# A hybrid decoder layer on eight cores: the hidden state rounded to bf16 before its transposes

**Profile.** One profiled execution on the slowest core, in us unless ns is written; L12 is line 12 of the kernel. 1 busy time (PEld: TensorE's weight loads), 2 busy tenths in 40 slices (PEclk: granted clock), 3 DMA queues, 4 the chain that ended last, 5 costly groups with the idle time before them and its releaser, 6 DMA issues.

```text
span 2291.0 us, 26799 instructions; the slowest of 8 cores (2278.6 to 2291.0 us)
## 1 busy us (share of the span) xinstructions
PE 1672.9 (73%) x8472; PEld 789.1 (34%) x8472; DVE 1061.7 (46%) x1783; ACT 443.1 (19%) x759; POOL 395.6 (17%) x359
## 2 busy tenths in 40 slices
PE   1513578778797878869687777978788696878895
PEld 0201333333343423334233333433333343433342
DVE  2412544545545364543645354453645436454533
ACT  0201213310132102320033101321123201331110
POOL 0434200211112110220103111121102201121101
PEclk9666799879998889979898898988999798988997
DMA  9999131114311241103411142112511044111543
GB/s 204 138 101 108 20 129 46 60 31 164 105 44 36 83 165 60 43 27 122 150 48 60 38 161 95 44 42 76 176 57 47 24 132 148 46 51 51 166 137 112
DMA packets 115977, 203.06 MB, mean 89 GB/s; under 512 B 53595, under 2 KB 59627, under 8 KB 115841
## 3 DMA queue, kind: packets, MB, share of 16 engines
q1 hardware_dynamic: 57924, 161.47, 22.0%
q0 software_dynamic: 57920, 39.89, 11.8%
HBM read 207.65 MB, written 34.08 MB: 106 GB/s over the span
## 4 chain that ended last, share of the span: by engine, by line
PE 57%; DVE 14%; DMA 11%; issue 10%; POOL 5%; SPq 1%; DVEq 1%; ACT 1%; POOLq 0%; ACTq 0%
PE PB L279 38%; PE PB L572 13%; DMA wgu_s<-w_ffn_gate 4%; PE PB L288 3%; DMA WGU<-wgu_s 3%; DVE H L825 3%; DMA wd_s<-w_ffn_down 2%; POOL LSP L1124 2%; POOL PT L1166 2%; DMA BTOK<-b_in 1%; DVE SGF L1078 1%; DMA out<-H 1%; DVE VG L1010 1%; DVE HT L907 1%; POOL PT L1169 1%
## 5 line engine op out<-in xcount | busy, mean ns | idle before, releaser
L279 PE MATMUL PB<-HT,WGU 128*128 128x512 bf16 x2816 | 724.9, 419 | 90.4 <-DMA WGU<-wgu_s 82.9
L279 PEld LDWEIGHTS PB<-HT,WGU 128*128 128x128 bf16 x2816 | 295.9, 107 | 493.3 <-issue 239.8
L572 PE MATMUL PB<-WD,AT 128*128 128x512 bf16 x1408 | 313.7, 379 | 1.4 <-DMA WD<-wd_s 1.1
L1078 DVE SCALAR_TENSOR_TENSOR SGF<-SGF,PB 128x512 f32<-128x512 f32 x176 | 120.6, 685 | 348.4 <-ACT SGF L790 348.4
L790 ACT ACTIVATE SGF<-PB 128x512 f32<-128x512 f32 x176 | 105.1, 597 | 770.1 <-PE PB L279 715.6
L572 PEld LDWEIGHTS PB<-WD,AT 128*128 128x128 bf16 x1408 | 135.3, 98 | 168.1 <-issue 17.5
L449 PE MATMUL PB<-VS,PT 128*128 128x65 bf16 x256 | 37.0, 214 | 207.6 <-POOL PT L1169 142.0
L288 PE MATMUL PB<-IDENT,H 128*128 128x128 f32 x512 | 82.4, 315 | 124.8 <-DVE H L825 120.6
L1166 POOL TENSOR_TENSOR PT<-PT,MCUR 128x512 bf16<-128x512 bf16 x64 | 83.9, 1311 | 442.3 <-ACT PT L722 442.3
L279 PE MATMUL PB<-HT,W_IN 128*128 128x512 bf16 (+1 forms) x640 | 147.5, 383 | 12.9 <-DVE HT L907 12.9
L1083 DVE SCALAR_TENSOR_TENSOR AT<-SGF,PB 128x512 bf16<-128x512 f32 x176 | 120.9, 687 | 65.6 <-PE PB L279 55.0
(11 more groups left out here) (135 smaller groups left out, 1810.4 us busy)
## 6 DMA issues: line engine op xcount, KB each, us to landing
WGU<-wgu_s SPq DMA_DIRECT2D x176, 512.0 KB, 3.2
WD<-wd_s SPq DMA_DIRECT2D x176, 256.0 KB, 2.6
H<-x SPq DMA_DIRECT2D x32, 512.0 KB, 4.0
out<-H POOLq DMA_DIRECT2D x32, 512.0 KB, 3.3
wgu_s<-w_ffn_gate POOLq DMA_DIRECT2D x22, 256.0 KB, 20.7
wgu_s<-w_ffn_up POOLq DMA_DIRECT2D x22, 256.0 KB, 20.9
wd_s<-w_ffn_down POOLq DMA_DIRECT2D x22, 256.0 KB, 18.5
W_IN<-w_in POOLq DMA_DIRECT2D x1, 4640.0 KB, 42.5
```

What stands on the lines that cost most here:

```text
L279: i = pe.matmul(out_ap, lhsT=l, rhs=r, start=(idx == 0), stop=(idx == n - 1))
L572: i = pe.matmul(PB[4 + j][:, :], lhsT=AT[:, fc, j * 128:(j + 1) * 128], rhs=WD[n % 3][:, sub, :], start=(fc == 0), stop=(fc == NFC - 1))
L1078: dve.scalar_tensor_tensor(out=SGF[:], in0=SGF[:], scalar=1.0, in1=PB[pg][:, :], op0=ALU.add, op1=ALU.mult).then_inc(sgx, 1)
```

**Old kernel.**

| measure | before |
| --- | --- |
| time, median of 3 runs | 2299.12 us (2297.66 to 2492.09) |
| profiled execution, its own time | 2293.14 us |
| its span, slowest core (range of the cores) | 2291.0 us (2278.6 to 2291.0) |
| TensorE busy, matmuls | 1672.9 us, 73% of the span |
| VectorE busy | 1061.7 us, 46% |
| ScalarE busy | 443.1 us, 19% |
| GpSimd busy | 395.6 us, 17% |
| mean granted clock of TensorE, core 3 | 0.869 of full speed |
| the chain that ended last, by engine | PE 57%, DVE 14%, DMA 11%, issue 10%, POOL 5%, ACT 1% |

**Computes.**

```python
h = layer_norm(concat([meta, x]), ln_in_g, ln_in_b)
mix = hybrid_mixer(h, w_in, b_in, w_gate_lr2, b_gate_lr2, sinks, gla_norm_g, w_out)
                               # 8 heads of window attention beside 4 of gated linear attention
h = layer_norm(ALPHA * h + mix, ln1_g, ln1_b)
ffn = (silu(h @ w_gate) * (h @ w_up)) @ w_down           # d_ff = 2816
h = layer_norm(ALPHA * h + ffn, ln2_g, ln2_b)
return h[:, N_META:]
```

**Modification.** The f32 transposes of a tile wrote two PSUM banks, four pieces in each, and ScalarE copied one bank and VectorE the other to bf16. Now ScalarE first rounds the whole tile of h to bf16 into OTOK, TensorE transposes the 8 bf16 pieces into one bank seen as bf16, and ScalarE alone copies that bank. VectorE's copies are gone; new waits guard OTOK between its three users. Tile j of a block uses bank j. The core of the diff:

```diff
-            def transposes(src, banks, done, n, frees):
-                for half in range(2):
-                    pb = banks[half]
-                    bank(pb)
-                    for k in range(4):
-                        kk = half * 4 + k
-                        i = pe.transpose(out=PB[pb][:, k * 128:(k + 1) * 128], in_=src[:, kk * 128:(kk + 1) * 128],
-                                         identity=IDENT[:])
-                    i.then_inc(done, 1)
-                    free[pb] = ((frees[half], n + 1),)
+            def transposes(pb, rounded, done, n, copied):
+
+                pe.wait_ge(rounded, n + 1)
+                bank(pb)
+                for kk in range(8):
+                    i = pe.transpose(out=PBH[pb][:, kk * 128:(kk + 1) * 128], in_=OTOK[:, kk * 128:(kk + 1) * 128], identity=IDB[:])
+                i.then_inc(done, 1)
+                free[pb] = ((copied, n + 1),)
...
 # TensorE, ln_head and h_transposes
-                    pe.wait_ge(ln_b["i"], T + 1)
-                    transposes(H[b % 2][:, j, :], (0, 1) if j % 2 == 0 else (2, 3), tr0, T, (ht0a, ht0d))
+                    transposes(j, hb0, tr0, T, ht0)
...
-                    pe.wait_ge(ln_b["o"], T + 1)
-                    transposes(H[b % 2][:, j, :], (0, 1) if j % 2 == 0 else (2, 3), tr1, T, (ht1a, ht1d))
+                    transposes(j, hb1, tr1, T, ht1)
...
 # ScalarE, ln_head
-                    act.wait_ge(tr0, 2 * T + 1)
+                    act.wait_ge(tr0, T + 1)
                     if j == 0 and b > 0:
                         act.wait_ge(p_r, 4 * b)
-                    act.activation(out=HT0[:, 0:4, j * 128:(j + 1) * 128], in_=PB[0 if j % 2 == 0 else 2][:].rearrange("p (k t) -> p k t", k=4),
-                                   func=AF.Copy).then_inc(ht0a, 1)
-                for j in range(4):
+                    act.activation(out=HT0[:, :, j * 128:(j + 1) * 128], in_=PBH[j][:, :].rearrange("p (k t) -> p k t", k=8),
+                                   func=AF.Copy).then_inc(ht0, 1)
+                for j in range(4):
+                    T = 4 * b + j
                     if j > 0:
                         copy(j - 1)
-                    yield
+                    elif b > 0:
+                        act.wait_ge(p_t, 4 * b)
+                    yield
+                    act.wait_ge(ln_b["i"], T + 1)
+                    act.activation(out=OTOK[:], in_=H[b % 2][:, j, :], func=AF.Copy).then_inc(hb0, 1)
                     yield
...
 # ScalarE, h_copies
-                    act.wait_ge(tr1, 2 * T + 1)
+                    act.wait_ge(ln_b["o"], T + 1)
+                    if j == 0:
+                        act.wait_ge(p_t, T + 4)
+                    act.activation(out=OTOK[:], in_=H[b % 2][:, j, :], func=AF.Copy).then_inc(hb1, 1)
+                    act.wait_ge(tr1, T + 1)
                     if j == 0 and b > 0:
                         act.wait_ge(p_u, NFC * b)
-                    act.activation(out=HT1[:, 0:4, j * 128:(j + 1) * 128], in_=PB[0 if j % 2 == 0 else 2][:].rearrange("p (k t) -> p k t", k=4),
-                                   func=AF.Copy).then_inc(ht1a, 1)
+                    act.activation(out=HT1[:, :, j * 128:(j + 1) * 128], in_=PBH[j][:, :].rearrange("p (k t) -> p k t", k=8),
+                                   func=AF.Copy).then_inc(ht1, 1)
...
 # VectorE, ln_head: the copies of HT0 go (h_copies, for HT1, goes as a whole)
-                def copy(j):
+                for j in range(4):
                     T = 4 * b + j
-                    dve.wait_ge(tr0, 2 * T + 2)
-                    if j == 0 and b > 0:
-                        dve.wait_ge(p_r, 4 * b)
-                    dve.tensor_copy(out=HT0[:, 4:8, j * 128:(j + 1) * 128],
-                                    in_=PB[1 if j % 2 == 0 else 3][:].rearrange("p (k t) -> p k t", k=4)).then_inc(ht0d, 1)
-                for j in range(4):
-                    T = 4 * b + j
-                    if j > 0:
-                        copy(j - 1)
                     dve.wait_ge(x_ld[j], 16 * (b + 1))
...
 # VectorE, normalised
+                if k == 0 and j == 0:
+                    dve.wait_ge(tr0, 4 * b + 4)
                 if k == 0 and T > 0:
                     dve.wait_ge(p_t, T)
```

More of the change, by code:

```diff
@@ L240, in build @@
         mt_tr, mt_ht, mt_v, mt_k, mt_kmt, mt_vm = (sem(n) for n in ("mt_tr", "mt_ht", "mt_v", "mt_k", "mt_kmt", "mt_vm"))
-        tr0, tr1, ht0a, ht0d, ht1a, ht1d = (sem(n) for n in ("tr0", "tr1", "ht0a", "ht0d", "ht1a", "ht1d"))
+        hb0, hb1, tr0, tr1, ht0, ht1 = (sem(n) for n in ("hb0", "hb1", "tr0", "tr1", "ht0", "ht1"))
         (p_q, q_a, q_d, p_k, k_a, k_d, p_vs, vs_rdy, kprev, vprev, p_sc, p_sp, p_sm, e_c, e_p, e_m, m_c, m_p, p_pv,
@@ L358, in projections @@
             def projections(b):
-                pe.wait_ge(ht0a, 4 * b + 4)
-                pe.wait_ge(ht0d, 4 * b + 4)
+                pe.wait_ge(ht0, 4 * b + 4)
                 bank(0)
@@ L551, in ffn @@
                     if fc == 0:
-                        pe.wait_ge(ht1a, 4 * b + 4)
-                        pe.wait_ge(ht1d, 4 * b + 4)
+                        pe.wait_ge(ht1, 4 * b + 4)
                     pe.wait_ge(wgu_ld[n % 2], 16 * (n // 2 + 1))
@@ L920, in ln_head @@
                     yield
-                copy(3)
                 yield
@@ L1060, in mixer @@
                 yield from tiles(b)
-            def h_copies(b):
-                for j in range(4):
[L1064 to L1069, removed]
-                    yield
             def ffn(b):
@@ L1089, in ffn @@
                     if hf == 0:
-                        dve.wait_ge(tr1, 8 * b + 8)
+                        dve.wait_ge(hb1, 4 * b + 4)
                     for j in range(4):
@@ L1110, in vector @@
             meta_head()
-            period(turns(True, False, False), none(), none(), none(), mixer(0), h_copies(0))
+            period(turns(True, False, False), none(), none(), none(), mixer(0), none())
             for b in range(nblk):
@@ L1114, in vector @@
                 period(turns(nx, b > 0, True), ffn(b), last_ln(b - 1) if b > 0 else none(), none(),
-                       mixer(b + 1) if nx else none(), h_copies(b + 1) if nx else none())
+                       mixer(b + 1) if nx else none(), none())
             for _ in last_ln(nblk - 1):
```

**Forecast.** The prediction took TensorE to set the pace in the down projection and VectorE in the head, where TensorE waits. Its terms, -12 + 11 - 10 = -11 us, gave about 2287 us, range 2268 to 2305.

**Outcome.** New time over old: 0.994, so faster.

The changed kernel took 2286.64 us in the median (2284.82 us at the lowest) against 2300.76 us before: a ratio of 0.994, 95% interval 0.9918 to 0.9963, so about 14 us or 0.6% faster (9 to 19 us by the interval). One run of the four of each kernel took 8% longer (2463.55 and 2492.09 us; in the first of these, one die had a lower granted clock); the ratios leave out all such runs, the medians don't.

What follows compares the result with a forecast made beforehand.

Steps and rivals of the forecast that it cites:

- shorter transposes in the down projection: Down projection: eight bf16 transposes take 0.45 us against 0.87, saving 0.42 us in each of 28 tiles, 12 us less.
- a longer chain in the head: Head: ScalarE's rounding adds 1.26 us per tile, partly offset by shorter transposes and VectorE's dropped casts; 11 us more.
- a wait gone ahead of the projections: Before the projections: about 1.5 us of TensorE's 1.65 us wait for VectorE's last cast goes, 10 us less in seven blocks.
- The first block: First block's head: VectorE's wait for transposes goes, but DMA engines are 90% busy through 229 us, so nothing was counted.

**Why the prediction was right.**

The forecast was 11 us less, about 2287 us; the kernel took 14 us less, 2286.64 us. Each of the forecast's three terms (shorter transposes in the down projection, a longer chain in the head, a wait gone ahead of the projections) had the right sign and about the right size. They came to 9 us less together, where 11 were forecast; an effect that the forecast left out brought 7 more, and the first gate groups took 2 back. That the time was hit within 1 us is luck: the change was 3 us larger than the sum, the 2299.12 us of the kernel before less 11 are 2288, and the interval of the ratio is 10 us wide.

**Down projection: 12 us less were forecast, 12.5 us measured.** TensorE is the limit in this stage, so what its transposes save is gained: eight of them take 0.44 us of its time in bf16 (the forecast read 0.45) and 0.87 us in f32, four times a block, and the stage went from 42.26 to 40.48 us a block, 12.5 us in seven. With f32 transposes put back there, and ScalarE still doing all copies, the stage took 42.21 us again and the kernel 9 us more (14 us in the mean span of its profile). This is the largest part of the gain, and it isn't VectorE's relief from its casts. The Trainium skill, "TensorE: Matmul & The Clock Gate", section "Wait — 56ns, not 53.3ns?", gives 55.6 ns from start to start for back-to-back matmuls of 128 columns at the full clock; the trace agrees for transposes, with 0.44 us for eight in bf16.

**Head: 11 us more were forecast, 1.70 us a block or 12 us in seven measured.** In the head, where the next block's tiles are normalised between gate and up groups, ScalarE's rounding stands between VectorE's scaling and the transposes and put 1.15 us there (from 0.22 to 1.37 us; 1.26 was estimated). In return 0.60 us of cast left VectorE's chain for three tiles in four, and the transposes gave 0.37 to 0.55 us. That made up for most of it. What the sum did not price is the clock of the gate and up groups. Behind each of the three later tiles the group is 0.2 to 0.3 us slower, as TensorE idles longer and the granted clock in it fell from 0.72 to 0.66. Behind the first tile it is 0.9 us slower, but the group ahead of that tile gained as much (4.60 to 3.75 us, granted 0.67 to 0.85), so there the low clock only moved. Some 0.9 us a block in all were left out, and the 1.15 us had been put 0.11 too high for each of four tiles: that 1.6 us a block were forecast and 1.70 measured owes something to luck. With the rounding done twice the kernel took 47 us more, and TensorE waited 1.15 us longer for each tile, so the pass is on the path in full. The Trainium skill, "ScalarE: Activation LUTs", section "What ACT_TABLE_LOAD costs", gives an ACTIVATE with immediate operands 186 ns and 0.833 ns a column, an estimated 1.04 us for 1024 columns; the trace has 1.06 us.

**Wait ahead of the projections: 10 us less were forecast, 1.26 us a block or 9 us measured.** Before, the input projections waited 1.65 us for VectorE's last cast, which stood behind AT (the product of gate and up) and so behind the up group; the forecast let 1.5 us of it go. ScalarE copies right after its tanh, while the up group still runs, and the wait is gone. With the last half tile copied by VectorE again, the wait came back at 1.30 us a block.

**Left out: 0.94 us a block, 6.6 us in seven, behind the projections.** The stages there do the same work in both kernels, but fewer of their groups run at the low clock in the changed one (0.94 of full speed against 0.87 in the first tile's V group, the matmuls that project V of its linear attention; 0.78 against 0.71 in gate and up group 16, counted from 0). With the last half tile back on VectorE, and with it the wait ahead of the projections, they took 1.89 us a block more, and the kernel 21 us more than changed. So in this kernel that wait costs more than its length; the forecast counted the length alone. How much more is not settled: the 0.94 us that the change brought are half of what putting the wait back cost, and with the rounding done twice the V group fell to 0.82 without any such wait, so something besides that wait moves this clock too. Against it went 0.26 us a block in the first gate groups, hardly clear of the spread between cores. All four kernels of the experiments show it as well (0.28 to 0.34 us), and what they share with the changed kernel is that ScalarE alone copies HT1, the transposed input of the feed-forward part; by which way that would cost time is open.

**The first block: nothing was forecast and next to nothing came**, with its gate groups starting at 282.4 us instead of 283.1. VectorE's freed time in that head hardly brought the start of the gate groups forward. The forecast put this down to the weight casts on the DMA engines; no run tested that.

Main cause of the outcome: bf16 transposes take 12.5 us from the down projection, where TensorE is the limit; the wait that ScalarE's copy removed ahead of the projections gives 9 us, and some 7 us more come at a higher clock behind it, at least in part by the same wait; the rounding on the head's chain takes 12 us back, and the first gate groups 2 us. That leaves 14 us, 0.6% of the time, where 39 us of VectorE's work had gone.

**What to carry to other kernels.**

A cast ahead of a transpose pays where TensorE is the limit and the engine that casts can run ahead; where the transpose waits for fresh data, the cast's whole length stands on the chain, however idle its engine is. When a copy moves to another engine, look at what stood ahead of it in the old engine's queue: a short wait at a stage's border went here because the new engine reaches its copy earlier, not because the copy is faster. Cut two traces at the same instructions, and average over cores and blocks, before believing the span of the slowest core.

**What the runs showed of the hardware.**

- An idle stretch of TensorE can cost more than its length. A 1.3 us wait put back in each block left the matmuls right behind it at full clock, but 30 us later a V group ran at 0.61 of full speed in the mean instead of 0.94; the wait cost 9 us in seven blocks, and the groups behind it 13 us. How the one brings about the other was not traced.
- VectorE's copy of 512 columns from PSUM took 0.42 us where the bank held bf16, with the last half tile copied by VectorE, against 0.69 us for its cast from f32 in the kernel before.
- Eight 128x128 bf16 transposes fill one PSUM bank, and ScalarE empties it in 1.02 us, where two half tiles in f32 took it and VectorE 0.59 us and 0.69 us.
